# Table stage of a hybrid block: low parts on GpSimd, one gathered row per block on VectorE, two scaled one-hot buffers

**Trace summary.** The page is one execution under the profiler, slowest core; times in us unless marked ns, Lnnn a source line. Parts: engine busy times, 40 slices in busy tenths (PEclk is TensorE's granted clock), DMA queues, the critical chain, the costliest instruction groups (busy, mean ns, idle before and its releaser), DMA issues.

```text
span 3801.5 us, 55133 instructions
## 1 busy us (share of the span) xinstructions
PE 3762.2 (99%) x20205; PEld 3452.8 (91%) x20205; DVE 2359.6 (62%) x4032; ACT 1263.2 (33%) x1639; POOL 1708.2 (45%) x1452
## 2 busy tenths in 40 slices
PE   8999999999999999999999999999999999999999
PEld 5778778888888887889999999999999999999999
DVE  5482453000000207886978888888888888888887
ACT  3433453333333323224642222222232222222222
POOL 1444334444444663444025555455544555654232
PEclk9999999999999999999999999999999999999999
DMA  6222112222222322224579899889888898889786
GB/s 208 89 89 100 67 67 88 99 99 90 98 99 99 134 99 104 106 105 153 218 281 340 322 339 332 316 320 331 327 290 296 318 338 312 319 315 335 278 292 216
DMA packets 187939, 800.91 MB, mean 211 GB/s; under 512 B 21024, under 2 KB 59944, under 8 KB 134440
## 3 DMA queue, kind: packets, MB, share of 16 engines
q1 hardware_dynamic: 100864, 492.61, 35.8%
q0 software_dynamic: 83840, 303.09, 22.3%
q10 hardware_dynamic: 3128, 3.88, 0.5%
HBM read 762.39 MB, written 37.09 MB: 210 GB/s over the span
## 4 chain that ended last, share of the span: by engine, by line
PE 94%; DMA 2%; DVE 2%; issue 1%; ACT 0%; POOL 0%; ACTq 0%; POOLq 0%; SPq 0%; DVEq 0%
PE bank L1816 94%; DMA grow<-v_rows,g_col 2%; DVE w_lo L1634 0%; DMA grow<-u_rows,g_col 0%; DVE g_acc L1669 0%; DMA tables<-wt 0%; PE bank L1985 0%; DVE xT L1688 0%; ACT w_hi L835 0%; POOL w_lo L766 0%; POOL grow L803 0%; DVE arena L1238 0%; PE bank L1992 0%; DVE arena L1247 0%; DVE smax L1364 0%
## 5 line engine op out<-in xcount | busy, mean ns | idle before, releaser
L675 POOL TENSOR_TENSOR p_lo<-ring,p_hi 128x512 fp32r<-128x512 f32 x432 | 563.5, 1305 | 669.3 <-ACT p_hi L835 669.3
L1816 PE MATMUL bank<-h_hi,w_hi 128*128 128x368 f32 (+1 forms) x2304 | 781.2, 339 | 10.2 <-DVE w_lo L1634 4.0
L1816 PE MATMUL bank<-h_lo,w_hi 128*128 128x368 f32 (+1 forms) x2304 | 775.4, 337 | 0.0
L1816 PE MATMUL bank<-h_hi,w_lo 128*128 128x368 f32 (+1 forms) x2304 | 775.2, 336 | 0.0
L1816 PE MATMUL bank<-act_hi,w_hi 128*128 128x368 f32 x2048 | 676.3, 330 | 0.5 <-DVE xT L1688 0.5
L1816 PE MATMUL bank<-act_hi,w_lo 128*128 128x368 f32 x2048 | 675.6, 330 | 0.0
L1816 PE MATMUL bank<-act_lo,w_hi 128*128 128x368 f32 x2048 | 671.1, 328 | 0.0
L835 ACT ACTIVATE w_hi<-ring 128x1024 fp32r<-128x1024 f32 (+1 forms) x351 | 408.6, 1168 | 680.4 <-PE bank L1816 653.5
L803 POOL DMA_INDIRECT grow<-v_rows,g_col x288 | 383.8, 1332 | 530.8 <-DVE g_acc L1669 358.3
L803 POOL DMA_INDIRECT grow<-u_rows,g_col x288 | 369.0, 1281 | 560.2 <-DVE grow L1662 243.8
L835 ACT ACTIVATE p_hi<-ring 128x512 fp32r<-128x512 f32 x464 | 292.7, 632 | 789.0 <-PE bank L1816 784.7
(11 more groups left out here) (224 smaller groups left out, 5410.0 us busy)
## 6 DMA issues: line engine op xcount, KB each, us to landing
ring<-w_exp SPq DMA_DIRECT2D x182, 1024.0 KB
ring_more<-w_exp SPq DMA_DIRECT2D x74, 1024.0 KB
ring<-w_mix SPq DMA_DIRECT2D x64, 1024.0 KB, 4.9
tables<-wt SPq DMA_DIRECT2D x12, 2048.0 KB, 6.5
wg<-tables SPq DMA_DIRECT2D x96, 256.0 KB
ring<-w_qk SPq DMA_DIRECT2D x20, 1024.0 KB, 4.9
ring<-w_o SPq DMA_DIRECT2D x16, 1024.0 KB, 4.9
ring<-w_pq SPq DMA_DIRECT2D x16, 1024.0 KB
```

The source lines that it names most:

```text
L675: nc.gpsimd.tensor_tensor(p_lo[:, part, :], ring[slot][:, part, :], p_hi[:, part, :].bitcast(F32), ALU.subtract).then_inc(quarter_lo, 1)
L1816: return nc.tensor.matmul(out, lhsT, rhs, start=start, stop=stop)
```

**Starting point.**

| | value |
|---|---|
| profiled execution | 3803.27 us, its span 3801.5 us |
| TensorE (PE) busy | 3762.2 us, 99% of the span |
| VectorE (DVE) busy | 2359.6 us, 62% |
| GpSimd (POOL) busy | 1708.2 us, 45% |
| ScalarE (ACT) busy | 1263.2 us, 33% |
| table stage | about 1772 to 1951 us |
| VectorE busy, 1800 to 1920 us | 119.7 of 120 us |
| GpSimd busy, 1800 to 1950 us | 0 |
| TensorE waits recorded, whole span | some 35 us, 12.0 of them in one near the start |

**Task.**

```python
def peer(h, w_peer_q, peer_keys, peer_u, peer_v):
    q = (h @ w_peer_q).reshape(B, S, PEER_HEADS, 2, PEER_HALF)
    s = jnp.einsum('bshcd,hckd->bshck', q, peer_keys)
    ...                                     # top 16 of each half, then top 16 of the 256 sums
    idx = jnp.take_along_axis(cidx, fpos, axis=-1)
    g = jax.nn.softmax(fv, axis=-1)
    def block(args):                        # 128 tokens
        xt, it, gt = args
        u = peer_u[it]
        act = jax.nn.gelu(jnp.einsum('thkd,td->thk', u, xt)) * gt
        return jnp.einsum('thk,thkd->td', act, peer_v[it])
```

**Modification.** In the table stage the low part of the next u tile goes from VectorE to GpSimd. VectorE multiplies one gathered row of u (two halves, buffers `grow0` and `grow1`) in each of the 12 blocks instead, and GpSimd gathers it. `ohB` has two buffers instead of four, and some buffers are placed elsewhere. VectorE enters the stage on the copied tokens, no longer on the low part of its first tile. After the stage one row goes with each of five tiles (seven rows before), the loop takes 20 rows a turn instead of 22, and the last rows of u are spread over five steps instead of four.

```diff
-R_DVE = R_TAB + 1
+R_DVE = R_TAB + NTB + 1
-MORE_DOT = (2, 5, 8, 10, 12, 14)
+MORE_DOT = (5, 9, 11, 14)
-FIRST_ROWS = (1, 2, 2, 1, 1)
-N_FIRST = sum(FIRST_ROWS)
+FIRST_ROWS = (1, 1, 1, 1, 1)
+N_TAB = NTB
+N_FIRST = N_TAB + sum(FIRST_ROWS)
-G_TURN, T_LAST, N_TURN = 6, 4, 12
+G_TURN, T_LAST, N_TURN = 6, 5, 12
-        ohB = [place(f"ohB{i}", 180.5 + 4 * i, [HT, P]) for i in range(4)]
+        ohB = [place(f"ohB{i}", 179 + 4 * i, [HT, P]) for i in range(2)]
 ...
 # GpSimd
-            with pool.Fori(2, R_DVE // 2) as t:
+            with pool.Fori(2, R_TAB // 2) as t:
                 for b in range(2):
                     low(2 * t + b, b)
-            low(R_DVE - 1, (R_DVE - 1) % 2)
+            low(R_TAB, R_TAB % 2)
 ...
-                        if first == 0 and isinstance(t, int) and t == 0 and b == 1 and half == 1:
-                            pool.wait_ge(tab_out[1], 16 * (NTB // 2))
 ...
-            gather(0, half_rows[0], g_both, 0)
-            with pool.Fori(1, X_TURNS) as t:
+            pool.wait_ge(x_put, 32 * NS)
+            for r in range(N_TAB):
+                pool.wait_ge(gath_col, r + 1)
+                for half in range(2):
+                    if r:
+                        pool.wait_ge(gath_free, 2 * r + half - 1)
+                    pool.sem_inc(pool_held, 1)
+                    pool.indirect_dma_start(grow[half][:, :], None, half_rows[0],
+                                            bass.IndirectOffsetOnAxis(g_col[r % 4][:, half:half + 1], 0)).then_inc(gath_in[half], 16)
+                column(g_both, r + 2, (r + 2) % 4)
+                low(R_TAB + 1 + r, (R_TAB + 1 + r) % 2)
+            with pool.Fori(N_TAB // 4, X_TURNS) as t:
                 gather(0, half_rows[0], g_both, t)
 ...
 # VectorE
-            dve.wait_ge(split_lo, R_DVE)
+            dve.wait_ge(tok_copied, 4)
+
+            def table_row(r):
+
+                for half in range(2):
+                    row = grow[half][:, :].rearrange("p (a n) -> p a n", a=KC // 2)
+                    of = slice(half * (KC // 2), (half + 1) * (KC // 2))
+                    dve.wait_ge(gath_in[half], 16 * r + 16)
+                    v.scalar_tensor_tensor(out=row, in0=row, scalar=1.0, in1=h_tok[:, of, :], op0=ALU.mult, op1=ALU.mult,
+                                           accum_out=(g_dot, g_more)[half][:, bass.ds(r, 1)]).then_inc(gath_free, 1)
 ...
-                        v.tensor_scalar(ohB[q][:, i, :], iota[:, :], rst[b][:, 1, c:c + 1], rst[b][:, 2, c:c + 1],
+                        v.tensor_scalar(ohB[q % 2][:, i, :], iota[:, :], rst[b][:, 1, c:c + 1], rst[b][:, 2, c:c + 1],
                                         ALU.is_equal, ALU.mult).then_inc(oh_b, 1)
                     if q == min(2, parts - 1):
-                        low((b + 1) % 2, 2 * t + b + R_TAB + 2)
+                        table_row(2 * t + b)
```

More of the change, by code:

```diff
@@ L224, in hybrid_block @@
         ohA = [place("ohA", 112, [KC, S])[:, HT * i:HT * i + HT, TM:] for i in range(2)]
-        ohB = [place(f"ohB{i}", 180.5 + 4 * i, [HT, P]) for i in range(4)]
-        wt = [place(f"wt{i}", (144, 164.5)[i], [NKEYS, TB]) for i in range(2)]
+        ohB = [place(f"ohB{i}", 179 + 4 * i, [HT, P]) for i in range(2)]
+        wt = [place(f"wt{i}", 144 + 16 * i, [NKEYS, TB]) for i in range(2)]
         act_hi = [place("act_hi", 155.5, [JG, ND], F32R)[:, :, :], place("act_hi2", 32, [KC, S], F32R)[:, 0:JG, 0:TM]]
@@ L232, in hybrid_block @@
         g_more = ones[:, :]
-        g_twice = place("g_twice", 202, [PAIRS])
+        g_twice = place("g_twice", 189, [PAIRS])
         g_both = spare[:, 0:2 * PAIRS].bitcast(U32).rearrange("p (a b) -> p a b", b=2)
         half_rows = [w.rearrange("r (a n) -> (r a) n", a=2) for w in (u_rows, v_rows)]
-        gel = [place(f"gel{i}", 196.5 + 1.5 * i, [ND]) for i in range(2)]
-        rst = [place(f"rst{i}", 199.5 + 0.375 * i, [3, TB]) for i in range(2)]
+        gel = [place(f"gel{i}", 199.5 + ND / 256 * i, [ND]) for i in range(2)]
+        rst = [place(f"rst{i}", 176 + 0.375 * i, [3, TB]) for i in range(2)]
         g_w = spare[:, 2 * PAIRS:]
@@ L243, in hybrid_block @@
         x_h = place("x_h", 144, [D])
-        x_of = place("x_of", 201.5, [PAIRS])
-        x_wof = place("x_wof", 202, [PAIRS])
+        x_of = place("x_of", 188, [PAIRS])
+        x_wof = place("x_wof", 188.5, [PAIRS])
         x_idx = place("x_idx", 203.75, [NX])
@@ L322, in hybrid_block @@
         grec = at(MV + 64, TT * PH)
-        routeT = at(XL, 3, TM)
+        routeT = place("routeT", 195, [3, TM])
         bank = [ctx.enter_context(nc.psum_tensor(f"bank{i}", [P, S], F32)) for i in range(8)]
@@ L1622, in _ @@
             dve.wait_ge(tab_mm, TAB_PARTS)
+            dve.wait_ge(gath_free, 2 * N_TAB)
             dve.sem_inc(gath_free, 4)
@@ L1647, in weigh @@
                 v.tensor_tensor(act_lo[a][:, j, 0:ND], raw, act_hi[a][:, j, 0:ND].bitcast(F32), ALU.subtract).then_inc(act_ok, 1)
-            dve.wait_ge(tok_copied, 4)
+            dve.wait_ge(split_lo, R_DVE)
             def half_row(n, b, half):
                 to = 2 * b + half
-                dve.wait_ge(gath_in[to], 8 * n + 16 - 8 * b)
+                dve.wait_ge(gath_in[to], 8 * n + (16 + 8 * N_TAB, 8 - 8 * N_TAB)[b])
                 return grow[to][:, :].rearrange("p (a n) -> p a n", a=KC // 2)
@@ L1763, in added @@
                     gather_add(N_ADD * (g - G_TURN - 1) + N_TURN + m, (N_TURN + m) % 2)
-            done = 0
+            done = N_TAB
             for n in range(R_TAB + NTB + 1, R_V + 2):
@@ L2206, in tables @@
                             ins = mm(bank[4 + 2 * (q % 2) + half][:, i * P:(i + 1) * P], ohA[q % 2][:, at_row, :],
-                                     ohB[q][:, at_row, :])
+                                     ohB[q % 2][:, at_row, :])
                         ins.then_inc(tab_mm, 1)
```

**Estimate beforehand.** VectorE was taken to set the pace in the table stage, standing still while GpSimd subtracts: 3802.8 + 47 (ten blocks) + 8 (block 0) + 2 (last block) - 6 (behind the tables) = 3854, taken as 3851 us, range 3824 to 3868.

**Effect.** New time over old: 1.013, so slower.

The changed kernel took 3850.53 us (median of 4 runs, 3846.86 to 3853.93) beside 3801.02 us for the kernel before (3798.93 to 3802.95): ratio 1.013, 95% interval 1.0113 to 1.0148. The profiled execution has a span of 3847.6 us, 46.1 us more than the 3801.5 us before.

A forecast was written before the change was run, and what follows sets the result against it.

The forecast's parts named there:

- VectorE paces the table stage, TensorE has 0.1 us a block to spare: Table stage: VectorE makes one-hots without a gap, 15.24 us a block before the change; TensorE's own work is 15.15 us.
- The row costs on VectorE what the low part had cost there: Table stage, VectorE: 2.2 us of low part leaves, one gathered row with two products of 1.15 us comes.
- VectorE stands still while GpSimd subtracts, 4.6 us a block: Table stage: GpSimd's low part holds VectorE up about 4.6 us, so a block takes 15.33 + 4.6 = 19.9 us.
- 47 us over ten blocks: Table stage: VectorE's loss of about 4.6 us in each block adds up to 47 us over some ten blocks.
- 8 us in block 0, since the first row comes late, and 2 in the last: Block 0: gather starts after 16 small transfers, its low part follows, about 8 us more; short last block: 2 us more.
- 6 us back behind the tables: Stretch behind the tables: with twelve rows done earlier and one row a tile, some 6 us come back.
- Nothing from the loop: Loop: TensorE bounds it at full clock, so 20 rows instead of 22 a turn give nothing.
- The strongest way to the other side: Table stage: VectorE held little, first row in time, only 6 us gain shows: 3797 us; faster by over 0.2%: chance 0.08.
- The 3 us then taken off: Whole sum: 3854 us lowered to 3851, since part of a low part may fall where VectorE waits anyway.

**Why the prediction was right.**

3851 us was predicted and 3850.5 us measured, against 3801.0 before. The main cause of the 49.5 us lost is the subtraction (the low part of a weight tile) that now runs on GpSimd while VectorE makes one-hots: with the twelve subtractions of the table stage left out, and all else of the change kept, the kernel took 3806.2 us.

- **VectorE paces the table stage, TensorE has 0.1 us a block to spare.** Right. With VectorE's work at 15.33 us a block, blocks took 15.3 us; with the subtractions back on VectorE, beside the rows, it had 17.5 us of work and most blocks took 17.5.
- **The row costs on VectorE what the low part had cost there.** Right: two products of 1.15 us against 2.2 us. That swap alone could gain nothing.
- **VectorE stands still while GpSimd subtracts, 4.6 us a block.** Right, slightly too large: one of the eight scaled one-hots of a group took about 4.6 us in each full block instead of 0.34, so the group took 4.27 us longer. Moving the low parts alone made the kernel 30 us slower, though VectorE had 2.2 us less to do in each block; halving them halved the loss, to 2.06 us. The forecast had read the hold from comparisons and products of two tensors only; that a scaled one-hot, which reads one tensor and two numbers for each partition, is held as well was an extrapolation, and it held. The Trainium skill, SBUF — State Buffer, section "SBUF: two separate sides", says that VectorE and GpSimd share one pair of ports under an exclusive lock held for a whole instruction, and that VectorE needs it in a two-port mode, or for two SBUF inputs while GpSimd's instruction reads SBUF. These traces agree for the two kinds with two tensor inputs: the comparison (4.25 us instead of 1.21) and the row product (3.65 and, in the last block, 5.61 instead of 1.21). The scaled one-hot (4.6 instead of 0.34) fits only if it ran in a two-port mode, which no trace here shows.
- **47 us over ten blocks.** Measured 42.8 us: 19.54 less 15.25 us, ten times. The forecast added GpSimd's whole 4.6 us to a block; the held one-hot's 4.6 us contain the 0.34 that it takes anyway, so 4.27 were lost.
- **8 us in block 0, since the first row comes late, and 2 in the last.** Measured 10.2 and 0. In block 0 VectorE waited 6.04 us for the first row, and its product took 2.4 us longer beside a subtraction, so the next one-hots were ready 8.4 us late, as forecast. What the forecast hadn't was TensorE's clock: after 8.8 us without work it was granted 0.50, and sixteen products took 3.4 us instead of 1.8. How much of block 0 the subtraction costs isn't shown: with the subtractions left out the row landed 2.6 us later, and the block took 27.25 us, only 0.5 less. In the last block the subtraction held a row product for 4.4 us (5.61 us instead of 1.21), but the last one-hots had been made by then, and the tile was done after 11.57 us as before.
- **6 us back behind the tables.** Right: 6.41 us. A tile of 12.07 us became 8.0, and the next wait went too, since the gathers no longer wait for the stores of tables and VectorE no longer waits for rows in front of its low parts. All four kernels with twelve rows in the table stage needed 64.0 us for this stretch; the one that moved the low parts alone needed 70.8, the kernel before 70.4.
- **Nothing from the loop.** Right: between 2100 and 3100 us no wait of TensorE is recorded in either kernel; 22 rows or 20 a turn make no difference there.
- **The strongest way to the other side**, GpSimd holding VectorE up little and the first row landing in time, didn't happen. Without any subtraction on GpSimd the kernel took 3806 us and not the 3797 us of that way, since the first row is late all the same.

The terms came to 51 us and measured 46.6: 4 too much, 2 too little, 2 too much. The 3 us then taken off, since part of a low part might fall where VectorE waits anyway, weren't found in the ten blocks, where each low part cost its 4.3 us; what cost nothing was the one in the last block. The forecast also started from 3802.8 us, 1.8 above the median of all four runs before. That all this cancelled to within 1 us is luck; that each term was met within 5 us is not.

**What to carry to other kernels.**

Before work is moved from VectorE to GpSimd, look in the profile for a place where both already run at once, compare the durations there with those of the same instructions alone, and check that the kind of instruction is the same as where the work is to go. If they are stretched, as the three kinds met here were, the price of the move is GpSimd's own time, taken from VectorE. An instruction of 2.2 us on VectorE that becomes 4.6 us on GpSimd was here a loss of 2.1 us a block (17.35 against 15.25), not a gain of 2.2, because VectorE set the pace. Such a hold-up is recorded as busy time, so look for the longest of a group of equal instructions (the median of `ohB` stayed at 0.34 us, its maximum went to 4.6), not for waits. When early work is added in front of a stage, check what the engine that feeds it has to finish first.

**What the runs showed of the hardware that wasn't expected.**

- The holding is mutual, and the instruction that waits is recorded as running. GpSimd's subtraction was recorded with 5.57 us beside VectorE's comparison and with 4.54 us in block 0, where VectorE was idle as it began; VectorE's first scaled one-hot behind such a subtraction with 4.59.
- Waits of TensorE of about 2 us were followed in some blocks by a granted clock of 0.91 over the 19 us of the block (a mean: 2.4 GHz, with a part at 1.2), and the quarter behind such a wait took 5.47 us instead of 3.79 where it was read, with the low parts alone moved. In the changed kernel, at 19.6 us a block, this happened in five of ten blocks and lengthened none. In the two kernels at 17.35 and 17.5 us a block (the low parts alone moved; the low parts back on VectorE) it happened in two blocks each, and these took 1.6 us longer (17.35 to 19.0, 17.5 to 19.2). With the subtractions halved, at 17.4 us a block, no wait in these ten blocks was longer than 1.5 us, the granted clock stayed at 1.00, and no block grew. So such a wait cost time only where TensorE had little left to make good; why it is followed by the lower clock in some blocks and not in others isn't shown.
